# Down product of a feed-forward block: order of its tiles and steps, order of work in the second up pair, and a renumbering of PSUM banks

**Profiler page.** The page is one execution under the profiler, slowest core; times in us unless marked ns, Lnnn a source line. Parts: engine busy times, 40 slices in busy tenths (PEclk is TensorE's granted clock), DMA queues, the critical chain, the costliest instruction groups (busy, mean ns, idle before and its releaser), DMA issues.

```text
span 1414.0 us, 20049 instructions
## 1 busy us (share of the span) xinstructions
PE 1370.4 (97%) x7717; PEld 1155.9 (82%) x7717; DVE 795.5 (56%) x1286; ACT 593.8 (42%) x919; POOL 196.4 (14%) x197
## 2 busy tenths in 40 slices
PE   7999999989899999899999999999999999999997
PEld 6999988967677888788888888888888788787885
DVE  6324553257787557765656656566565634545443
ACT  7324444146567444543333433333333444434342
POOL 3000001213100001322132221312211000000000
PEclk9999999999999999999999999999999999999999
DMA  7222112326222422212212122221212677565652
GB/s 252 67 61 60 52 65 82 99 61 226 82 100 95 129 90 90 76 62 78 78 62 92 61 78 69 70 93 61 78 62 88 199 236 249 194 195 166 208 184 91
DMA packets 102373, 157.05 MB, mean 111 GB/s; under 512 B 6844, under 2 KB 76253, under 8 KB 102166
## 3 DMA queue, kind: packets, MB, share of 16 engines
q1 hardware_dynamic: 94088, 127.51, 28.2%
q0 software_dynamic: 8224, 28.69, 5.8%
HBM read 125.40 MB, written 30.77 MB: 110 GB/s over the span
## 4 chain that ended last, share of the span: by engine, by line
PE 92%; DVE 3%; ACT 2%; DMA 2%; issue 1%; POOL 0%; SPq 0%; ACTq 0%; POOLq 0%; DVEq 0%
PE PS L2362 31%; PE PS L2468 18%; PE PS L2011 11%; PE PS L2351 6%; PE PS L2112 5%; PE PS L2000 5%; PE PS L2377 5%; PE PS L2187 2%; PE PS L2262 2%; PE PS L2035 2%; PE PS L2483 1%; PE PS L2118 1%; PE PS L2304 1%; DMA f_raw<-f_scratch 1%; PE PS L2277 1%
## 5 line engine op out<-in xcount | busy, mean ns | idle before, releaser
L2468 PE MATMUL PS<-dw,f_split 128*128 128x512 f32 x1224 | 280.8, 390 | 6.1 <-DVE y_tmp L1969 4.2
L2468 PEld LDWEIGHTS PS<-dw,f_split 128*128 128x128 f32 x1224 | 228.9, 188 | 55.5 <-DVE y_tmp L1969 5.9
L1459 DVE TENSOR_TENSOR dw<-raw,dw 128x1024 fp32r<-128x1024 f32 x72 | 88.2, 1225 | 134.2 <-ACT dw L1309 134.2
L1309 ACT ACTIVATE dw<-raw 128x1024 fp32r<-128x1024 f32 x72 | 76.3, 1060 | 125.3 <-DMA raw<-in_w_down 103.8
L2362 PE MATMUL PS<-act_hi,up_w 128*128 128x512 f32 x424 | 109.3, 390 | 1.6 <-DVE up_w L1459 1.6
L2362 PE MATMUL PS<-act_lo,up_w 128*128 128x512 f32 x396 | 108.6, 396 | 0.0
L2362 PE MATMUL PS<-act_hi,s_split 128*128 128x512 f32 x368 | 99.0, 391 | 0.0
L1262 ACT ACTIVATE s_split<-s_sum 128x512 fp32r<-128x512 f32 x69 | 43.7, 633 | 126.6 <-POOL s_sum L1024 79.2
L2362 PEld LDWEIGHTS PS<-act_hi,up_w 128*128 128x128 f32 x424 | 79.4, 188 | 18.5 <-DVE up_w L1459 2.0
L2362 PEld LDWEIGHTS PS<-act_lo,up_w 128*128 128x128 f32 x396 | 72.6, 188 | 14.4
L2362 PEld LDWEIGHTS PS<-act_hi,s_split 128*128 128x128 f32 x368 | 67.6, 188 | 12.8
(11 more groups left out here) (396 smaller groups left out, 2708.3 us busy)
## 6 DMA issues: line engine op xcount, KB each, us to landing
raw<-in_w_down SPq DMA_DIRECT2D x72, 512.0 KB, 3.9
raw<-in_w_up SPq DMA_DIRECT2D x48, 512.0 KB, 4.1
f_scratch<-f_out SPq DMA_DIRECT2D x24, 576.0 KB, 4.0
f_raw<-f_scratch SPq DMA_DIRECT2D x72, 192.0 KB, 2.7
raw<-in_w_in SPq DMA_DIRECT2D x18, 512.0 KB, 4.7
x_in<-in_x_prompt SPq DMA_DIRECT2D x8, 512.0 KB, 5.8
raw<-in_w_out SPq DMA_DIRECT2D x8, 512.0 KB, 3.6
x_res<-in_x_prompt SPq DMA_DIRECT2D x8, 512.0 KB, 4.3
```

What stands on the lines that cost most here:

```text
L1309: act.activation(down_weight(n, 0), raw[:, n % 2, :], ACT.Copy).then_inc(dw_hi_ready, 1)
L1459: return dve.tensor_tensor(out, a, hi.bitcast(F32), ALU.subtract)
L2468: last = pe.matmul(PS[:, down_banks(q) + h, :], f_split[:, n % 4, fp, i * P:(i + 1) * P], down_weight(n, wp)[:, h * 512:(h + 1) * 512], st ...
```

**Old kernel.**

- time, median of 3: 1418.44 us (1414.96 to 1419.35)
- the profiled execution's own time: 1415.73 us
- its span in the profile: 1414.0 us
- TensorE matmul busy: 1370.4 us, 97% of the span
- VectorE, ScalarE, GpSimd busy: 56%, 42%, 14%
- granted TensorE clock, mean: 0.996
- chain that ended last, TensorE's share: 92%
- down product, lines 2468 and 2483: 18% and 2% of that chain

**Task.**

```python
D_MODEL, D_FF, FFN_CONV = 1024, 3072, 3
# x: 1024 prompt rows and 8 x 16 sample rows, 1152 in all, float32
h2 = rms_norm(x, norm_g[2])
gate, val = jnp.split(h2 @ w_up, 2, axis=-1)             # w_up 1024 x 6144
gate_c, ffn_conv_new = causal_dwconv(gate, ffn_conv_h, ffn_conv_w, ffn_conv_b)
f = (jax.nn.gelu(gate_c) * val) @ w_down                 # w_down 3072 x 1024
x = x + rms_norm(f, norm_g[3])
```

**Modification.** In the down product, the first three steps of the second and third pass are done tile by tile: three steps of the first tile, then of the second, then of the third. All other steps ahead of the last four stay as they were. The last four steps keep their order of tiles, but wait for the splits of each step as they come to it, and in the first two tiles a step does both halves before the next step. In the second up pair, ScalarE, VectorE and GpSimd do the same work in another order, with waits to fit, and ScalarE copies the first chain result ahead of the first pair's gelu. The samples' product takes bank 3, and the products "P5" and "P4" take 4 and 5 (they had 3, 4 and, for the samples, 5); the down product's second tile waits no more for the last value sums, its third does.

```diff
@@ -239,7 +239,7 @@
     return sum(is_second(i) for i in range(n))
 
 
-B_CHAIN, B_P2, B_P3, B_P5, B_P4, B_S, B_ST = range(7)
+B_CHAIN, B_P2, B_P3, B_S, B_P5, B_P4, B_ST = range(7)
 FIRST_G1, FIRST_V1, FIRST_S, FIRST_G2, FIRST_V2 = 0, 1, 2, 3, 7
 S1, S2, S4, GATE, S3, VAL, W11 = range(1, 8)
 SUM1, SUM2, SUM4, SUM3 = range(1, 5)
@@ -249,6 +249,8 @@
 
     if isinstance(j, int) and j == 0:
         return {W11: 1, GATE: 2, VAL: 3}[name]
+    if isinstance(j, int) and j == 1:
+        return 3 + {S1: 1, S2: 2, GATE: 3, S4: 4, VAL: 5, S3: 6}[name]
     return j * 6 + (name - 3)
 
 
@@ -260,6 +262,11 @@
 STATES_AT, STATE_ROWS_AT = range(4, 10), range(8, 14)
 X1_BACK_AT = range(8, 8 + 2 * NT, 2)
 LAST_STEPS = range(NSTEPS_D - 4, NSTEPS_D)
+DOWN_STEPS = []
+for pass_start in range(0, NSTEPS_D, FT):
+    together = 3 if pass_start else 1
+    DOWN_STEPS.append(range(pass_start, pass_start + together))
+    DOWN_STEPS += [range(n, n + 1) for n in range(pass_start + together, min(pass_start + FT, LAST_STEPS[0]))]
 
 
 def down_banks(q):
@@ -1033,7 +1040,9 @@
                     pool.wait_ge(p3_done, j - 1)
                 pool.wait_ge(sums_ready, sum_count(j, SUM2))
                 pool.tensor_tensor(sum_of("s4"), w12, sum_of("s2"), ALU.subtract).then_inc(sums_ready, 1)
-                if not (isinstance(j, int) and j == 1):
+                if isinstance(j, int) and j == 1:
+                    pool.wait_ge(fconv_ready, 1)
+                else:
                     pool.wait_ge(p7_done, j - 1)
                 pool.wait_ge(up_lo_ready, split_count(j, GATE))
                 pool.tensor_tensor(sum_of("s3"), w11, w21, ALU.subtract).then_inc(sums_ready, 1)
@@ -1337,11 +1346,16 @@
                 else:
                     act.wait_ge(p4_done, j - 1)
                 val_hi(j)
-                gelu(j - 1)
+                if first:
+                    act.wait_ge(fconv_ready, 1)
+                else:
+                    gelu(j - 1)
                 take_bank(p1_done, j, B_CHAIN, gate_left, p1_copied)
                 if first:
+                    sum_hi(1, "s3", SUM3)
                     t_operand_hi("t3")
                     t_operand_hi("t4")
+                    gelu(0)
                 take_bank(p6_done, j, B_CHAIN, gate_right, u2_copied)
                 if not last:
                     sum_hi(j + 1, "s1", SUM1)
@@ -1398,12 +1412,11 @@
             act.wait_ge(t_summed, HT)
             t_operand_hi("t2")
             sum_hi(1, "s2", SUM2)
+            take_bank(g2_done, 1, FIRST_G2, gate_right, g2_copied)
+            gate_hi(1)
+            sample_gate(0)
+            t_operand_hi("t1")
             sum_hi(1, "s4", SUM4)
-            t_operand_hi("t1")
-            take_bank(g2_done, 1, FIRST_G2, gate_right, g2_copied)
-            sample_gate(0)
-            gate_hi(1)
-            sum_hi(1, "s3", SUM3)
             take_bank(v2_done, 1, FIRST_V2, val_right, v2_copied)
             up_tile(1, first=True)
             with act.Fori(2, FT - 1) as j:
@@ -1907,13 +1920,15 @@
                 if not first:
                     val_sums(j - 1)
                 val_lo(j)
-                if not first:
+                if first:
+                    sum_lo(1, "s3", S3, SUM3)
+                    t_operand_lo("t3", 3)
+                else:
                     dve.wait_ge(f_stored, j * 16 - 16)
                 make_f(j - 1)
                 history(j)
                 left_sum(j)
                 if first:
-                    t_operand_lo("t3", 3)
                     t_operand_lo("t4", 4)
                 right_sum(j)
                 if not last:
@@ -1936,13 +1951,12 @@
             history(0)
             sum_lo(1, "s1", S1, SUM2)
             dve.wait_ge(t4_ready, HT)
+            sum_lo(1, "s2", S2, SUM4)
+            gate_lo(1)
+            convolve(0)
             t_operand_lo("t2", 1)
-            sum_lo(1, "s2", S2, SUM4)
+            t_operand_lo("t1", 2)
             sum_lo(1, "s4", S4, SUM4)
-            gate_lo(1)
-            t_operand_lo("t1", 2)
-            convolve(0)
-            sum_lo(1, "s3", S3, SUM3)
             up_tile(1, first=True)
 
             before = step.n
@@ -2405,11 +2419,14 @@
                 else:
                     pe.wait_ge(val_taken, j - 1)
                 product(B_P5, "s1", t_block("t1")).then_inc(p5_done, 1)
+                if first:
+                    pe.wait_ge(up_lo_ready, split_count(1, S4))
                 product(B_P3, "s4", h2_block(KH, HALF)).then_inc(p3_done, 1)
                 pe.wait_ge(up_lo_ready, split_count(j, VAL))
                 sample_product(B_S)
                 pe.wait_ge(u2_copied, j)
                 if first:
+                    pe.wait_ge(up_lo_ready, split_count(1, S3))
                     pe.wait_ge(t_lo_ready, 3)
                 product(B_CHAIN, "s3", t_block("t3"), start=False).then_inc(p7_done, 1)
                 pe.wait_ge(f_ready, j)
@@ -2451,50 +2468,54 @@
                     last = turn(PS[0:18, 6 + c % 2, k * P:(k + 1) * P], ffn_state[:, 4 * c + k, :])
                 last.then_inc(ffn_turned, 1)
 
-            def down_step(n):
+            def down_tile(n, i, halves=range(2)):
 
                 tiles, k = divmod(n, FT)
-                pe.wait_ge(down_lo_ready, 2 * n + 2)
+                q = 3 * tiles + i
+                if k == 0 and q == 2:
+                    pe.wait_ge(val_taken, FT - 1)
+                if k == 0 and q == 3:
+                    pe.wait_ge(ffn_rows_ready, 6)
+                if k == 0 and q >= 4:
+                    pe.wait_ge(down_taken, q - 3)
+                for h in halves:
+                    for m, (fp, wp) in enumerate(((0, 0), (0, 1), (1, 0))):
+                        last = pe.matmul(PS[:, down_banks(q) + h, :], f_split[:, n % 4, fp, i * P:(i + 1) * P],
+                                         down_weight(n, wp)[:, h * 512:(h + 1) * 512],
+                                         start=(k == 0 and m == 0), stop=(k == FT - 1 and m == 2))
+                return last
+
+            def down_steps(steps):
+
                 for i in range(3):
-                    q = 3 * tiles + i
-                    if k == 0 and q == 1:
-                        pe.wait_ge(val_taken, FT - 1)
-                    if k == 0 and q == 3:
-                        pe.wait_ge(ffn_rows_ready, 6)
-                    if k == 0 and q >= 4:
-                        pe.wait_ge(down_taken, q - 3)
-                    for h in range(2):
-                        for m, (fp, wp) in enumerate(((0, 0), (0, 1), (1, 0))):
-                            last = pe.matmul(PS[:, down_banks(q) + h, :], f_split[:, n % 4, fp, i * P:(i + 1) * P],
-                                             down_weight(n, wp)[:, h * 512:(h + 1) * 512],
-                                             start=(k == 0 and m == 0), stop=(k == FT - 1 and m == 2))
-                    if k == FT - 1 and i < 2:
+                    for n in steps:
+                        if i == 0:
+                            pe.wait_ge(down_lo_ready, 2 * n + 2)
+                        last = down_tile(n, i)
+                        if i == 2:
+                            last.then_inc(step_done, 1)
+                    if steps[-1] % FT == FT - 1 and i < 2:
                         last.then_inc(down_done, 1)
-                last.then_inc(step_done, 1)
 
             def last_steps():
 
-                pe.wait_ge(down_lo_ready, 2 * NSTEPS_D)
-                for i in range(3):
-                    q = 6 + i
-                    for h in range(2):
-                        for n in LAST_STEPS:
-                            for m, (fp, wp) in enumerate(((0, 0), (0, 1), (1, 0))):
-                                last = pe.matmul(PS[:, down_banks(q) + h, :],
-                                                 f_split[:, n % 4, fp, i * P:(i + 1) * P],
-                                                 down_weight(n, wp)[:, h * 512:(h + 1) * 512],
-                                                 start=False, stop=(n == NSTEPS_D - 1 and m == 2))
-                        if q == NT - 1:
-                            last.then_inc(last_half_done, 1)
-                    if i < 2:
-                        last.then_inc(down_done, 1)
+                for i in range(2):
+                    for n in LAST_STEPS:
+                        if i == 0:
+                            pe.wait_ge(down_lo_ready, 2 * n + 2)
+                        last = down_tile(n, i)
+                    last.then_inc(down_done, 1)
+                for h in range(2):
+                    for n in LAST_STEPS:
+                        last = down_tile(n, 2, (h,))
+                    last.then_inc(last_half_done, 1)
 
             pe.wait_ge(u3_copied, FT - 1)
             pe.wait_ge(gate_summed, FT - 1)
-            for n in range(LAST_STEPS[0]):
-                down_step(n)
-                if n in STATES_AT:
-                    turn_states(STATES_AT.index(n))
+            for steps in DOWN_STEPS:
```

(3 more changed lines are left out.)

**Forecast.** TensorE was taken to bound the kernel in both changed places, so only its waits could be won: 4.2 + 3.6 + 1.4 + 3.5 = 12.7 us, giving 1406 us, range 1402 to 1412.

**Outcome.** Run time went down by 1.0%.

The changed kernel takes 1404.78 us (median of 6, 1402.91 to 1406.09) against 1418.24 us (median of 6, 1414.96 to 1420.74): ratio 0.9896, 95% interval 0.9884 to 0.9908, so 13 to 16 us faster. The profiled execution took 1405.42 us, its span is 1403.7 us.

The account below looks back on a forecast made before the run.

Parts of the forecast that it names:

- The waits that go: Down product: 4.2 us for y_tmp and 3.6 us for the last splits go; of 1.9 us for val_sum, 0.5 stays.
- The term that was mis-sized: Down product: gain counted as the waits' own lengths, 4.2 + 3.6 + 1.4 us.
- The second up pair: Second up pair: TensorE's waits of 1.6 and 3.3 us should go, part may return next pair; 3.5 of 4.9 us counted.
- The way to the other side: VectorE falls behind in the second pair, late ring refill stalls each pass by some us: 1421 us; no own chance given.
- The sum: Whole kernel: 4.2 + 3.6 + 1.4 + 3.5 = 12.7 us gained.

**Why the prediction was right.**

**What made the kernel faster:** TensorE no longer stands still in the down product. That stage, from the last transpose of samples to the end, fell from 319.4 to 307.4 us with the same matmuls, of a gain of 13.5 us in the medians. It falls apart into three pieces: with a joint wait for the last four splits put back alone it took 312.8 us, with single steps at the start of a pass put back alone 312.6 us. That is 5.4 and 5.2 us. The remaining 1.4 us are taken for the value-sum wait, which was cut by just that, from 1.9 to 0.5 us; this piece was not put back alone.

**The waits that go.** The step said that with three steps of a tile at a time TensorE comes to the second and third tile of a pass 4.1 and 8.2 us after the old pass ends, while the last reader that it waits for is done 4.5 us after, so that all 4.2 us of waits for old banks go; that three steps of one tile, 4.1 us, cover the 3.6 us for the last splits; and that 0.5 us stay of the value-sum wait. All three came out so, the last to the tenth: in the changed kernel TensorE waits 0.5 us in the whole down product. VectorE frees a bank pair every 2.65 us there, and TensorE asks for one every 4.1.

**The term that was mis-sized: a wait was priced at its own length.** The prediction summed 9.2 us of waits for the down product; the stage gave 12.0. Two costs come on top of a wait. One is the restart: with single steps put back, four waits of 4.0 us cost 5.2. The other is TensorE's clock: behind the 3.6 us wait of the kernel before, 3.8 us went by at granted clock 0.60, some 1.4 us lost, and the same came back, at 0.59, when the joint wait was put back. The mechanism was right, and this term came out 2.8 us too small.

**The second up pair.** The step said that 4.9 us of waits go and that 3.5 us net would stay, since VectorE is then hardly ahead of TensorE and part comes back in the next pair. The stage gave 3.2 us in the profile; with the old order put back the mean of span times granted clock, roughly the span at full clock, was 3.6 us longer, while the medians were the same (1404.85 and 1404.78 us) at a higher clock of those executions. The size was about right, the place was not: 2.1 us came back in the same pair, as a wait for ScalarE's copy of the samples' rows. Counted from the first transpose of samples, which evens out what attention lost ahead of it, TensorE was ready for this copy at 25.1 us instead of 32.0, and ScalarE made it at 26.6 instead of 29.4. What held the copy is a chain: ScalarE first splits three sums of the next pair's weights, GpSimd's sums wait for the next value weights, and their load was issued at 15.7 us, only 0.9 earlier than before (16.6). The load waits for the sixth split of the pair. Before, that was the value weights' own; in the new order it is that of the sum of weights s3, which ends 0.6 us behind it, after 8.0 us (586.4 to 594.4) in which VectorE had no gap. GpSimd's first sum then took 3.18 us instead of its usual 1.29, which alone is most of the 2.1 us.

So the reason that the prediction named, VectorE hardly ahead of TensorE in this pair, agrees with the trace; no experiment shows it by itself. With the split of the value weights moved forward the waits of the pair came to 3.3 us instead of 2.1 and the kernel took 1404.26 us, the same, but the load still waited for the split of s3, so that run does not say what an earlier load would have given.

**The way to the other side** was that the refill of the four buffers for weights and f, late because three steps end together, stalls each pass. It did not happen: in the changed kernel TensorE has no wait for a split in the down product at all.

**The sum.** 12.7 us were predicted and 13.5 measured (14.7 by the ratio, 12.2 at full clock). By stages the gain was 12.0 + 3.2 = 15.2 us against 9.2 + 3.5, so the sum was some 2.5 us short, mostly by the clock and the restarts behind waits. That the medians come within 0.8 us of it is in part luck, for chance falls of the clock, above all in attention (5.0 us), lie in both times.

**Rivals for the gain.** Not the bank numbers or the order of halves: with only these and the later value-sum wait left of the change, the kernel took 1419.25 against 1420.78 us, ratio 0.9992 (0.9975 to 1.0008). And the stretch of pairs from the third to the last transpose of samples, where only the bank numbers differ, took 466.5 us in every kernel.

**What to carry to other kernels.**

When the accumulators of one pass must be emptied before the next may use them, do the first few steps of the new pass tile by tile: the order in which banks are asked for then follows the pace at which they come free. Compare the two paces (4.1 and 2.65 us here) and the ring's room for the extra steps, and the gain can be read from the waits, with something added for restarts and for the clock behind long waits. Where an engine beside the bottleneck has no spare time, as VectorE in the second pair, reordering its work can move the wait: follow the chain on to the next load and the next engine before counting the gain. And where a wait goes by a count, a new order changes what the count means: look for every engine that uses it, the one that issues the loads too. Compare events of two profiles from a common mark near them, not by their times from the start.

**What the runs showed of the hardware.**

- The lower clock behind a wait of TensorE is not certain. Behind 3.3 us in the second pair it fell to 0.61 in the kernel before and stayed at 1.00 with the old order put back, with the same wait; behind 2.1 us it fell to 0.63 in the changed kernel, and behind waits of 1.9 and 2.5 us at the same place in two other executions it stayed at 1.00. Two executions with the same pair waits (3.3 and 0.9 us), one with the fall and one without, took 53.6 and 51.9 us for that stage: 1.6 us for one such fall.
- A stretch of attention that the change leaves alone cost 5.0 us more or nothing, by whether the clock was 0.50 or 1.00 from 296 to 309 us, and 2.4 us where it was low for about half as long. This alone is a third of the measured gain; single spans of such a kernel should be compared by stage.
- GpSimd's first sum of weights for the next pair took 3.18 us, where its median is 1.29 us, while VectorE split t4 from two tiles in SBUF. The changed kernel's timeline:

```profile
598.75 2.29 DVE L1472 TENSOR_TENSOR mix_r<-mix,act_lo 128x2048 fp32r<-128x2048 f32 x1
599.01 3.18 POOL L1031 TENSOR_TENSOR s_sum<-raw 128x512 f32<-128x512 f32 x1 [9.15 <-DMA raw<-in_w_up]
```

The split ends at 601.0 us and the sum at 602.2, 1.2 us later, which is the sum's usual length: it seems to have stood still meanwhile. It goes the other way too: VectorE's split of a sum, usually 0.68 us, took 1.79 us where it began 0.03 us behind such a sum of GpSimd, of 1.27 us, at 603.64 us. The Trainium skill, "GPSIMD Engine Reference", section 1, Specifications, lists GpSimd's SBUF interfaces as shared with VectorE, with contention when a VectorE instruction has two SBUF inputs; these rows agree.
